# Weight casts kept to two stages, earlier loads and a re-dealt order of work in a two-layer network with experts

### Which function is being tuned?

```python
for layer in range(2):
    h = modulate(rmsnorm(x, n1), shift, scale)
    y = even_mixer(h) if layer == 0 else odd_mixer(h)   # gated conv + RG-LRU | latent attention + long convolution
    x = x + gate1 * y
    h = modulate(rmsnorm(x, n2), shift2, scale2)
    y = swiglu(h) if layer == 0 else moe_swiglu(h)      # dense, d_ff 2816 | top 2 of 8 experts, d_ff 1408
    x = x + gate2 * y
return rmsnorm(x, final_norm)
```

### What was edited?

- Casts in DRAM: eight now go out in the convolution stage, each in two halves, and eight at the start of attention; none in the LRU. Indirect loads of the first part read the cast copy.
- Start: x comes in four transfers from a layout with contiguous partitions, two thirds of it ahead of three of the four first modulation weights; the first norm multiplies before the modulation is there.
- LRU: VectorE copies the projection out of PSUM in ScalarE's place, the next block's projection and copies are issued earlier, and GpSimd does the closing add and multiply of blocks 0 to 6.
- FFN and front: the first projections go half by half; the modulation weights come ahead of the down weights; the next layer's loads don't wait for its norm; the small norms use buffers of their own.
- Attention: the query weights have an SBUF place of their own and two pairs share ring buffers.
- Output and routing: the broadcast rows are fetched at the end of the convolution; logits are accumulated per column; the last rows are finished between routing steps; expert 0's weights are fetched during the output projection; row scatters go token tile by token tile.
- Experts: the sync engine fetches in pieces of 2,048 columns spread over the slots. End: all 16 gathers have buffers of their own, and GpSimd and ScalarE share the last scaling.

The core of the diff:

```diff
...
-        return out + [(tag, "d", g) for g in range(4)]
+        return out + [("mod", 1, 4 + 4 * tag[1] + g) for g in range(4)] + [(tag, "d", g) for g in range(4)]
     for u in range(2):
-        names += unit(("ffn", u)) + [("mod", 1, g) for g in range(4 + 4 * u, 8 + 4 * u)]
+        names += unit(("ffn", u))
     names += ["pa", "pb", "pc"] + [("pu", p) for p in range(3)]
     names += [("F", p) for p in range(4)] + [("iF", p) for p in range(4)]
-    names += ["wv", "wkn", "wqr", "wqs", "wqn"]
+    names += ["wvk", "wqrs"]
...
+    place[0] = l1base + 36864
+    wqn = sb("wqn", [128, 3, 1024], BF16)
...
-            project(0)
+            project_x(0)
+            project_gate(0)
...
+                    if n == 1 and j < 7:
+                        project_x(j + 1)
                 if j < 7:
-                    project(j + 1)
-                pe.wait_ge(*A.at(("U4", min(j + 1, 7))))
+                    project_gate(j + 1)
...
+                    if tag == ("ffn", 0) and jj == 0:
+
+                        for hh in range(2):
+                            pe.wait_ge(*A.at(("h", "n0b", 8 * hh + 7)))
+                            for k, kind in enumerate(("g", "u")):
+                                v = ring_ap((tag, kind, 0), 8, n)
+                                group(banks[2 * k + hh][:], [(v[:, kc, 0:128], H(kc, hh)) for kc in range(8)], (kind, tag, 0, hh))
+                        jj += 1
+                        continue
...
-                op(U4[:, 2:2 + T], pairs[0][:], AF.Copy).then_inc(*A.up(("U4", j)))
-                act.wait_ge(*A.at(("U4", j)))
+                act.wait_ge(*V.at(("U4", j)))
...
-            act.wait_ge(*ckv_st.at("all"))
-            act.wait_ge(*kr_st.at("all"))
...
+            def take_x(j):
+                dve.wait_ge(*P.at(("xb", j, 1)))
+                if j == 0:
+                    dve.wait_ge(*G.at("U4"))
+                else:
+                    dve.wait_ge(*V.at(("taps", j - 1)))
+                nc.vector.tensor_copy(U4[:, 2:2 + T], pairs[0][:]).then_inc(*V.up(("U4", j)))
...
-                tt(hd[0][:], hd[0][:], hd[1][:], ALU.add).then_inc(*V.up(("hsum", j)))
-                dve.wait_ge(*V.at(("hsum", j)))
-                dve.wait_ge(*A.at(("gl", j)))
-                tt(ym[4 + j][:], hd[0][:], gelu_of(j), ALU.mult).then_inc(*V.up(("yb", j)))
...
-            dve.wait_ge(*rows_in.at("front"))
...
+            row(4)
+            row(5)
...
+        def cast(n, lo=0, hi=8192):
             e, p = divmod(n, NCAST)
-            dma(experts_bf[p][e * 128:(e + 1) * 128, :],
-                W[f"l1_experts{p}"][e * 128:(e + 1) * 128, 0:8192]).then_inc(*cast_st.up("all", 16))
+            dma(experts_bf[p][e * 128:(e + 1) * 128, lo:hi],
+                W[f"l1_experts{p}"][e * 128:(e + 1) * 128, lo:hi]).then_inc(*cast_st.up("all", 16))
...
-                out=EW[b][:, GROUPS[g][0]:GROUPS[g][1]], out_offset=None, in_=W[f"l1_experts{g}"],
+                out=EW[b][:, GROUPS[g][0]:GROUPS[g][1]], out_offset=None, in_=W[f"l1_experts{g}"] if g else experts_bf[0],
...
+        pool.wait_ge(*x_in[2].at("all"))
+        for g in range(1, 4):
             load_mod(0, g)
...
-        for i, (L, g) in enumerate(MODS[0] + MODS[1]):
-            if i == 2:
-                for n in range(3):
-                    cast(n)
...
+        for j in range(7):
+            load_next((3, 1, 3, 1, 3, 1, 2)[j])
+            pool.wait_ge(*V.at(("lru", j, 1)))
+            nc.gpsimd.tensor_tensor(hd[0][:], hd[0][:], hd[1][:], ALU.add).then_inc(*G.up(("hsum", j)))
+            pool.wait_ge(*G.at(("hsum", j)))
+            pool.wait_ge(*A.at(("gl", j)))
+            nc.gpsimd.tensor_tensor(ym[4 + j][:], hd[0][:], gelu_of(j), ALU.mult).then_inc(*G.up(("yb", j)))
...
-        after(pool, G, "n1a")
-        nc.gpsimd.memset(kr_all[64:128, :], 0.0).then_inc(*G.up("kr_fill"))
...
+        after(pool, G, "ffn")
+        nc.gpsimd.memset(kr_all[64:128, :], 0.0).then_inc(*G.up("kr_fill"))
...
-        pool.wait_ge(*ckv_st.at("all"))
-        pool.wait_ge(*kr_st.at("all"))
         for i in range(2):
             nc.gpsimd.memset(Uh[i][:], 0.0).then_inc(*G.up("Uh"))
+        for n in range(CAST_H):
+            cast(n, 0, 4096)
+            cast(n, 4096, 8192)
         after(pool, G, "hconv")
         for i in range(2):
             nc.gpsimd.memset(qr[i][:], 0.0).then_inc(*G.up(("qr_fill", i)))
         for i in range(2):
             pool.wait_ge(*qmask_in[i].at("all"))
         nc.gpsimd.memset(dummy[:], 0.0).then_inc(*G.up("qr"))
-        load("wv", wview(W, "l1_wv", 0, 2, 0, 1024), 2, 1024)
-        load("wkn", wview(W, "l1_wk_nope", 0, 2, 0, 1024), 2, 1024)
-        load("wqr", wview(W, "l1_wq_rope", 0, 3, 0, 512), 3, 512)
-        load("wqs", wview(W, "l1_wq_rope_sw", 0, 3, 0, 512), 3, 512)
-        load("wqn", wview(W, "l1_wq_nope", 0, 3, 0, 1024), 3, 1024)
+        dma(wqn[:], wview(W, "l1_wq_nope", 0, 3, 0, 1024)).then_inc(*wqn_in.up("all", 16))
+        load_two("wvk", (wview(W, "l1_wv", 0, 2, 0, 1024), wview(W, "l1_wk_nope", 0, 2, 0, 1024)))
+        load_two("wqrs", (wview(W, "l1_wq_rope", 0, 3, 0, 512), wview(W, "l1_wq_rope_sw", 0, 3, 0, 512)))
         after(pool, G, "hspec")
-        for n in range(3, 8 * NCAST):
+        for n in range(CAST_H, 8 * NCAST):
             cast(n)
         for g in range(4):
             load(("out", 1, g), wview(W, "l1_w_out", 0, 12, g * 256, 256), 12, 256)
         after(pool, G, "attn")
-        pool.wait_ge(*rows_in.at("front"))
-        load_part(1, 2, 16384, DOWN)
-        after(pool, G, "out1")
         load_part(0, 2, 16384, DOWN)
         load_part(0, 3, DOWN, EWN)
+        after(pool, G, "out1")
         nc.gpsimd.tensor_copy(identb[:], ident[:]).then_inc(*G.up("identb"))
         pool.wait_ge(*zero_st.at("all"))
         pool.wait_ge(*V.at("q"))
-        for k in range(2):
-            for t in range(8):
+        for t in range(8):
+            for k in range(2):
                 pool.wait_ge(*V.at(("h2", t)))
                 nc.gpsimd.indirect_dma_start(
                     out=h_sorted, out_offset=bass.IndirectOffsetOnAxis(ap=qi[:, 8 * k + t:8 * k + t + 1], axis=0), in_=h2[t][:],
                     in_offset=None, bounds_check=row_bound, oob_is_err=False).then_inc(*sort_st.up("all", 16))
...
-        pool.wait_ge(*sort_st.at("all"))
-        load_part(1, 3, DOWN, EWN)
         pool.wait_ge(*V.at("ix"))
+        pool.wait_ge(*cast_st.at("all"))
         for g in range(3):
             check(0, g)
+        load_part(1, 2, 16384, 18432)
...
+            dma(xs[:, 2 * i:2 * i + 2, :].rearrange("p c t -> p (c t)"), x_d[:, 2 * i * T:(2 * i + 2) * T]).then_inc(*x_in[i].up("all", 16))
...
-        after(sp, None, "attn")
+        after(sp, None, "hspec")
         sp.wait_ge(*rows_st.at("all"))
         dma(gsrow[:], mod_rows[0:1, :].partition_broadcast(128)).then_inc(*rows_in.up("front", 16))
         dma(shrow[:], mod_rows[1:2, :].partition_broadcast(128)).then_inc(*rows_in.up("front", 16))
+        after(sp, None, "attn")
         sp.wait_ge(*cast_st.at("all"))
-        load_cast(1)
+        for i in range(4):
+            load_cast(0, i, 4096)
         after(sp, None, "out1")
         dma(tri[:], tri_d).then_inc(*moe_in2.up("all", 16))
-        load_cast(0)
+        sp.wait_ge(*V.at("shares"))
...
+            e, turn = s // 3 + 1, s % 3
+            if e < 8:
+                for i in ((0, 1), (3, 4), (6, 7))[turn]:
+                    load_cast(e, i, 2048)
             if s:
                 sp.wait_ge(*V.at(("y", s - 1)))
                 dma(y_sorted[(s - 1) * 128:s * 128, :], yrow[(s - 1) % 2][:]).then_inc(*yrow_st[(s - 1) % 2].up(s - 1, 16))
-            if s % 3 == 2 and s + 4 < NSLOT:
-                load_cast((s + 4) // 3)
+            if e < 8 and turn < 2:
+                load_cast(e, (2, 5)[turn], 2048)
...
```

More of the change, by code:

```diff
@@ L258, in program @@
     cva = [sb(f"cva{i}", [128, T]) for i in range(2)]
+    nt0 = [sb(f"nt0_{n}", [128, 512]) for n in range(16)]
     place[0] = norms
@@ L291, in program @@
     ckr = [sb(f"ckr{c}", [128, T]) for c in range(2)]
+    ctxf = sb("ctxf", [128, 2, LCTX])
+    ctxk = sb("ctxk", [64, LCTX])
+    ckvn_at = place[0]
     ckvn = sb("ckvn", [128, 2, T])
     krf = sb("krf", [64, T])
-    ctxf = sb("ctxf", [128, 2, LCTX])
-    ctxk = sb("ctxk", [64, LCTX])
+    rstdkv = [sb(f"rstdkv{i}", [128, 512]) for i in range(2)]
     place[0] = mixed
@@ L298, in program @@
     rt2 = [sb(f"rt2_{i}", [64, 512]) for i in range(2)]
+    sqf = [sb(f"sqf{i}", [128, 512], BF16) for i in range(10)]
+    ntf = nt + [sb(f"ntf{i}", [128, 512]) for i in range(3)]
+    assert place[0] <= mixed + 24576
     place[0] = l1base
@@ L305, in program @@
     hid1 = sb("hid1", [64, T])
+    share = sb("share", [128, 1], BF16)
+    assert place[0] <= ckvn_at
     dec = [sb(f"dec{i}", [128, 512]) for i in range(2)]
@@ L345, in program @@
     place[0] = lru_weights
+    gsrow = sb("gsrow", [128, D])
+    shrow = sb("shrow", [128, D])
```

(89 more changed lines are left out.)

313 lines of the change are left out of this document (173 added, 140 removed).

### What does the profiler show before the change?

One profiled execution on the slowest core, in us unless ns is written; L12 is line 12 of the kernel. 1 busy time (PEld: TensorE's weight loads), 2 busy tenths in 40 slices (PEclk: granted clock), 3 DMA queues, 4 the chain that ended last, 5 costly groups with the idle time before them and its releaser, 6 DMA issues.

```text
span 1888.3 us, 19277 instructions; the slowest of 8 cores (1842.2 to 1888.3 us)
## 1 busy us (share of the span) xinstructions
PE 1359.4 (72%) x6903; PEld 612.9 (32%) x6903; DVE 644.9 (34%) x853; ACT 644.1 (34%) x945; POOL 197.6 (10%) x267
## 2 busy tenths in 40 slices
PE   2665664879899566759989999186059888888680
PEld 0222221334444221224334444033024444444240
DVE  0336887232212314654424444116101111111116
ACT  2318885331011434432056666004012222222122
POOL 1000000000000100000010000000402222222113
PEclk9987776989899776869989999598579999999895
DMA  8999544403855262114999999861946889899817
GB/s 183 168 111 156 101 78 79 78 15 59 138 93 92 45 115 87 39 39 125 133 101 109 107 112 117 143 138 47 245 93 169 198 199 213 185 213 249 183 41 280
DMA packets 59101, 239.72 MB, mean 127 GB/s; under 512 B 18739, under 2 KB 18867, under 8 KB 49440
## 3 DMA queue, kind: packets, MB, share of 16 engines
q0 software_dynamic: 34464, 154.98, 51.7%
q1 hardware_dynamic: 24544, 83.51, 15.4%
HBM read 756.38 MB, written 62.17 MB: 433 GB/s over the span
## 4 chain that ended last, share of the span: by engine, by line
PE 58%; DMA 16%; ACT 11%; DVE 7%; issue 6%; POOL 1%; another core or an unknown queue 0%; SPq 0%; DVEq 0%; ACTq 0%; POOLq 0%
PE pair L463 42%; DMA experts_a<-l_experts,ixi 5%; PE pair L910 5%; PE pair L785 2%; PE pair L801 2%; PE pair L802 2%; PE pair L786 2%; DMA x<-xT 2%; DMA shrow<-mod_rows 2%; DMA experts_b<-l_experts,ixi 2%; DVE xc L1390 2%; DMA ring<-l_wq_nope 1%; DMA yg<-y_sorted,qi 1%; DMA h_sorted<-h,qi 1%; ACT a L1046 1%
## 5 line engine op out<-in xcount | busy, mean ns | idle before, releaser
L463 PE MATMUL pair<-h,ring 128*128 128x512 bf16 (+1 forms) x1456 | 358.7, 412 | 85.9 <-DMA ring<-l_w_in 26.3
L463 PEld LDWEIGHTS pair<-h,ring 128*128 128x128 bf16 (+1 forms) x1456 | 152.2, 105 | 292.8 <-issue 150.2
L463 PE MATMUL pair<-experts_a,hT 128*128 128x512 bf16 (+1 forms) x576 | 130.2, 383 | 60.5 <-DMA experts_a<-l_experts,ixi 46.4
L1728 DVE TENSOR_TENSOR actr<-sge,pair 128x512 bf16<-128x512 f32 (+1 forms) x72 | 46.3, 643 | 341.1 <-PE pair L463 338.0
L463 PE MATMUL pair<-experts_b,hT 128*128 128x512 bf16 (+1 forms) x576 | 121.6, 365 | 21.0 <-ACT hT L1241 17.2
L1204 ACT ACTIVATE pT<-pair 128x512 bf16<-128x512 f32 x192 | 114.2, 596 | 64.2 <-PE pair L786 64.2
L1248 ACT ACTIVATE sge<-pair 128x512 f32<-128x512 f32 (+1 forms) x72 | 40.5, 562 | 251.1 <-PE pair L463 251.1
L463 PE MATMUL pair<-ymix,ring 128*128 128x512 bf16 x384 | 93.0, 398 | 25.1 <-DVE ymix L1428 19.6
L463 PEld LDWEIGHTS pair<-experts_a,hT 128*128 128x128 bf16 x576 | 57.1, 102 | 124.7 <-issue 78.2
L1432 DVE SCALAR_TENSOR_TENSOR x<-pair,mod,x 128x512 f32<-128x512 f32 x64 | 48.0, 751 | 142.8 <-PE pair L463 140.6
L1064 ACT ACTIVATE sgt<-pair 128x512 f32<-128x512 f32 x44 | 26.3, 597 | 173.4 <-PE pair L463 173.4
(11 more groups left out here) (271 smaller groups left out, 1860.9 us busy)
## 6 DMA issues: line engine op xcount, KB each, us to landing
experts_bf<-l_experts POOLq DMA_DIRECT2D x16, 2048.0 KB, 123.7
ring<-l_w_mod POOLq DMA_DIRECT2D x24, 1024.0 KB, 15.6
y_sorted<-yrow SPq DMA_DIRECT2D x24, 512.0 KB, 7.4
experts_a<-experts_bf SPq DMA_DIRECT2D x24, 512.0 KB, 10.1
experts_a<-l_experts POOLq DMA_DIRECT2D x24, 512.0 KB, 12.0
experts_b<-experts_bf SPq DMA_DIRECT2D x24, 512.0 KB, 10.3
experts_b<-l_experts POOLq DMA_DIRECT2D x24, 512.0 KB, 12.4
ring<-l_w_in POOLq DMA_DIRECT2D x7, 1024.0 KB, 21.1
```

Of the source, the lines that this page charges most:

```text
L463: ins = mm(out, lhsT, rhs, start=(i == 0), stop=(i == len(pairs) - 1))
L1728: tt(actr[s % 2][:, p * 512:p * 512 + n], sge[t % 3][:, 0:n], banks[2 * (t % 2) + 1][:, 0:n], ALU.mult).then_inc(*V.up(("act", s, p)))
```

### How long did it take before?

| | before |
|---|---|
| device time, median of 3 | 1895.34 us (1895.24 to 1936.38) |
| the profiled execution | 1889.38 us |
| its span, slowest core | 1888.3 us (cores 1842.2 to 1888.3) |
| TensorE matmul busy | 1359.4 us (72%) |
| VectorE / ScalarE busy | 644.9 us / 644.1 us (34% each) |
| GpSimd busy | 197.6 us (10%) |
| mean granted TensorE clock of that core | 0.861 |
| moved by the core's DMA engines | 239.72 MB, mean 127 GB/s |

### Did it help?

The edit saved 3.3% of the run time.

The changed kernel took 1830.5 us in the median (1823.1 to 1830.5; a fourth execution, in which four cores ran at a lower granted clock and took up to 1966.2 us, is left out, as such executions are below). The ratio to the kernel before is 0.967, with a 95% interval of 0.960 to 0.974: 3.3% faster. The profiled execution took 1830.49 us, its slowest core 1829.4 us; the cores lie between 1767.8 and 1829.4 us, at granted clocks of 0.876 to 0.891 (0.861 to 0.869 before).

The account below looks back on a forecast made before the run. TensorE was busy for 72% of the span, most of the rest being waits for one named thing. Gains of 102 + 15 + 15 + 45 less 12 make 165 us, giving about 1730 us, 8 times in 10 between 1675 and 1790 us.

Parts of the forecast that it names:

- Four single waits: Four large TensorE waits ending with a DMA or what it holds back; about 22, 20, 35 and 25 us, 102 in all.
- input weights: Second layer's input weights, issued only after its norm: a 26.3 us wait, of which about 22 us was expected back.
- query weights: Query weights at the head of attention, behind other loads: taken as a 21.9 us wait, about 20 us expected back.
- broadcast rows: Two broadcast rows, fetched while thirteen casts fill the queues: 34.8 us within a 40.6 us wait, about 35 us expected back.
- sorted rows: Wait of 48.5 us for sorted rows, whose scatters share queues with an expert load; about 25 us expected back.
- First expert load in place: First expert load after the sorted rows, 20.3 us of wait, would already be in place: 15 us gained.
- LRU: Wait for xcb, 50.2 us in 8 blocks: earlier copies and two operations per block on GpSimd return about 15 us.
- Small gains: Start, half-by-half projections, front's norms, other expert waits and the end: small gains put at 45 us in all.
- Convolution: Eight casts fill about 160 us, most of the convolution, and may delay its matrices and attention's weights: 12 us cost.

### Why was the prediction wrong?

I forecast a gain of 165 us, to 1730 us with a range of 1675 to 1790 us; the kernel gained 65 us, to 1830.5 us. The direction was right, the size was not.

**What made the kernel faster.** Two causes made most of it: where the weight casts go, which gave 38 of 44 us at attention's end but has a price elsewhere, and the early loads and faster norms of the second layer's front, which gave 28.7 us. The larger stretch is attention's end, from its last exponential to the router logits, which fell from 121.2 to 76.9 us in the mean of the cores. Its cause is where the casts from float32 to bfloat16 in DRAM go. Before, thirteen of sixteen filled the DMA engines until after attention; now eight of them run in the convolution. The kernel before with nothing but this move took 83.1 us there, so the move brings 38 of the 44 us, and with all sixteen casts put back into attention the changed kernel took 164.5 us there and 1902 us or more as a whole. But the casts also cost the convolution and its neighbours 25.3 us, so that, by these two runs together, the move is worth about 13 us net of its price (an estimate, as the runs start from different kernels). It pays only because each of these casts goes out in two halves: with whole ones the changed kernel took 1912.8 us, and the kernel before with the move alone 1938.5 us.

The larger gain net of that price is the second layer's front, from the FFN to the first filter rounding: 28.7 us, and 36.4 us when no casts run in the convolution (93.4 us in place of 129.8). The weights are loaded before the norm, and TensorE's wait for them, 25.6 us in the mean of the cores, gave way to one of 9.1 us for the norm itself; its waits for the small norms fell from 21.7 to 3.0 us. This is read from the traces. No run puts these loads or norms back alone; the kernel before with only the casts moved kept its 24.2 to 27.5 us of waits there and took 131.2 us.

Now the steps of the forecast, against the change of each stretch.

- **Four single waits, 102 us forecast** (input weights 22, query weights 20, broadcast rows 35, sorted rows 25). Their stretches gave 28.7, 2.1, 44.3 and 14.5 us, 90 together, but about half of the first belongs to the small norms: early input weights brought 16.5 us (25.6 less 9.1), as the norm that hid behind them now makes TensorE wait. The broadcast rows were right, and tested by the run with only the casts moved. For the sorted rows the trace agrees: the last scatter landed in 2.75 us in place of 18.59, and the 32.7 us of wait that remain hold the sixteen scatters, which GpSimd issues about 1.25 us apart. The query weights were wrong, and it was a misreading. The 21.87 us that I took from the chain of waits were the time of a transfer from issue to landing, and TensorE worked for half of it. The timeline of the kernel before shows it:

```profile
946.14 10.52 PE L463 MATMUL pair<-ring,ckva 128*128 128x512 bf16 x48 [2.01 <-DVE ymix L1589]
...
960.81 1.46 PE L463 MATMUL pair<-cqn,ring 128*64 128x512 bf16 x3 [4.15 <-DMA ring<-l_wq_rope]
...
963.30 4.02 PE L463 MATMUL pair<-cqn,ring 128*64 128x512 bf16 x9 [1.02 <-DMA ring<-l_wq_rope_sw]
...
967.82 2.07 PE L463 MATMUL pair<-cqn,ring 128*128 128x512 bf16 x6 [0.51 <-DMA ring<-l_wq_nope]
```

  The waits for weights proper are the numbers in brackets beside a DMA: 5.7 us, and the first weights of that stage cost 5.6 us after the change.

- **First expert load in place, 15 us forecast.** The 20.3 us before the first slot's matmuls are gone (1.4 us, for the turned rows, are left), and yet the expert stretch as a whole grew by 3.4 us. The sync engine now fetches the cast weights in pieces spread over the slots, and two of them start together with the indirect load that TensorE waits for in an expert's third slot (13.5 us from issue to landing in the second expert's). With the pieces issued together a slot earlier the stretch took 399.6 us in place of 420.2: dealing them out costs 20.6 us, or 12.7 to 24.2 us against all runs with this expert code, and used up what the early load had gained.

- **LRU, 15 us forecast; it lost 10.3.** The sign was wrong. TensorE's wait for the bfloat16 input of the gates was read rightly as the end of a chain through ScalarE and VectorE, but GpSimd's part was counted as a gift to VectorE. GpSimd's add and multiply take 2.34 and 2.36 us where VectorE takes 1.22 us each, and a VectorE operation with two inputs in SBUF stands still beside them. With the add and multiply back on VectorE the LRU took 160.1 us in place of 166.7; with the old order and GpSimd kept 168.4; with both undone 158.2. So GpSimd's part costs 6.6 us in the new order, and the order, which was to give time back, costs 1.9 us without GpSimd. The last 1.8 us go with VectorE's copy or with what else differs; that stays open.

- **"Small gains", 45 us forecast; about 16 came.** This is the step that failed most. It rested on no row. The front's norms did give what the trace of before could have shown, 18.7 us of TensorE's waits; 19.9 us, what is left of the front's 36.4 us beside the input weights, are counted here. The rest gave nothing together. The start gave 5.2 us: x comes earlier, but three of the four modulation weights now come behind it, and TensorE waits 16.1 us for modulation weights there. The stretch up to the first down matmul lost 7.2 us: 128 matmuls for the next layer's modulation, 3.3 us, now stand in it, and behind them a wait of 4.9 us for the down weights. The end lost 1.5 us.

- **Convolution, 12 us of cost forecast.** From the first to the last filter rounding it grew by 12.4 us, and the match is luck: the full price is 25.3 us, counting the stretches beside it. With no casts there they took 7.7, 12.6 and 5.0 us less. That it isn't higher depends on the halves, which the forecast didn't speak of: with whole casts the rounding stretch took 162.5 us in place of 96.3, and the whole 1912.8 us, no faster than the kernel before.

Measured, with the casts' price of 7.7 and 5.0 us taken out of the stretches beside the convolution: single waits 82 us (16.5, 7.1, 44.3 and 14.5), first expert load -3, LRU -10, small gains 16, casts -25, together 60 us. Forecast: 102 + 15 + 15 + 45 - 12 = 165. The shortfall of 105 us is 20, 18, 25, 29 and 13, in that order. The range was too narrow above for a sum of which 45 us had no row behind it.

### What carries over to other kernels?

A duration in the chain of waits that belongs to a DMA runs from issue to landing; what can be gained is the idle time of the engine that waited for it, and that stands in the list of waits. Bulk transfers without a deadline belong in a stage with idle DMA engines, but every small transfer of that stage then waits behind them, so cut them short and look at the landing of the small ones. Before giving VectorE's work to GpSimd, look for what VectorE does at that moment, and how many SBUF inputs it reads. A match between a forecast cost and one stretch proves little: look at the stretches beside it too.

### What did the runs show of the hardware?

- A cast within DRAM as one transfer or as two halves moves the same bytes, but beside the convolution the mean packet of its queue was 18.7 KB against 7.3 KB, and a 256 KB load on another queue landed after 101.1 us at most against 40.2; with no casts beside it 6.5 us.
- A VectorE operation of 1024 columns with two SBUF inputs that began 0.25 us after a GpSimd operation took 3.19 us and ended 1.08 us after it; alone it takes 1.22 us. A copy out of PSUM beside a GpSimd operation kept its 1.23 us.
- GpSimd's add of two 128x1024 float32 arrays took 2.34 us, VectorE's 1.22 us.
